# Two changes of order in the weight stream: home slabs two places later, four adaLN slabs used inside the input projection

### What is the reference?

```python
for i in range(DEPTH):
    mod = (jax.nn.silu(cond) @ prm['w_ada'][i] + prm['b_ada'][i])[:, None, :]
    sh1, sc1, g1, sh2, sc2, g2 = jnp.split(mod, 6, axis=-1)
    h = rmsnorm(x, prm['norm_g'][i, 0]) * (1.0 + sc1) + sh1
    y = mixer_of_layer_i(h)      # i = 0: hyena_mixer, below
    x = x + g1 * y
    h = rmsnorm(x, prm['norm_g'][i, 1]) * (1.0 + sc2) + sh2
    x = x + g2 * hier_moe(h, ...)

def hyena_mixer(h, w_in, b_in, ...):
    u = short_conv3(h @ w_in + b_in, conv_w, conv_b).astype(jnp.float32)
    v, x1, x2 = jnp.split(u, 3, axis=-1)
    ...
    z = x1 * fft_long_conv(v, k_hat[:, 0], skip[0])
    z = x2 * fft_long_conv(z, k_hat[:, 1], skip[1])
    return z.astype(h.dtype) @ w_out + b_out

def hier_moe(h, w_rg, w_re, w1, w3, w2):
    ...
    hid = jax.nn.silu(jnp.einsum('nd,xdf->nxf', xt, w1)) * jnp.einsum('nd,xdf->nxf', xt, w3)
    y = jnp.einsum('nxf,xfd->nd', hid * combine[..., None].astype(hid.dtype), w2)
```

### Which lines change?

In each layer the four home slabs, with the wait ahead of them, come behind the first two slabs of the layer's experts in SyncE's order; before they came ahead of them. In layer 0 slabs 0 to 3 of adaLN map 2 move up in the stream, one each behind `w_in` slabs 4, 6, 8 and 10, and TensorE uses them behind tiles 9, 13, 17 and 21 of the input projection; the later uses of maps 2 and 3 move up in the Hyena stage accordingly. Home slabs take no place in the ring, and the count of ring slabs ahead of map 2's slab 4 stays the same.

```diff
-    before = [ada(0) + among("w_in", 12, 1, 0, KD, 2, 1.25) + ada(2) + ada(3) + ada(4) + pieces("w_out", 4) + ada(5),
+    w_in = among("w_in", 12, 1, 0, KD, 2, 1.25)
+    for k in range(4):
+        w_in.insert(w_in.index(("w_in", 4 + 2 * k)) + 1, ("ada", 2, k))
+    before = [ada(0) + w_in + ada(2, 4) + ada(3) + ada(4) + pieces("w_out", 4) + ada(5),
...
-        for what in before[i] + [("first", i)] + experts + [("further", i)]:
+        for what in before[i] + experts[0:2] + [("first", i)] + experts[2:] + [("further", i)]:
...
                 project(bank[m % 4][:, 0:NT], "w_in", m, "win_mm",
                         ready=(lambda k: h_ready(0, k)) if m == 0 else None)
+                if m in (9, 13, 17, 21):
+                    ada(2, (m - 9) // 4, (m - 9) // 4 + 1)
             pe.wait_ge(s("up_ready"), 24)
...
             to_rows(0)
-            ada(2, 0, 1)
+            ada(2, 4, 5)
             forward(0)
             to_rows(1)
-            ada(2, 1, 5)
+            ada(2, 5, 8)
             forward(1)
             inverse(0)
-            ada(2, 5, 8)
-            ada(3, 0, 3)
+            ada(3, 0, 4)
             to_rows(2)
             ada_turned(2)
-            ada(3, 3, 4)
+            ada(3, 4, 5)
             forward(2)
             inverse(1)
-            ada(3, 4, 8)
+            ada(3, 5, 8)
             ada(4, 0, 2)
```

### What did one profiled run look like?

The page is one execution under the profiler, slowest core; times in us unless marked ns, Lnnn a source line. Parts: engine busy times, 40 slices in busy tenths (PEclk is TensorE's granted clock), DMA queues, the critical chain, the costliest instruction groups (busy, mean ns, idle before and its releaser), DMA issues.

```text
span 1398.0 us, 17305 instructions
## 1 busy us (share of the span) xinstructions
PE 1343.8 (96%) x7140; PEld 743.5 (53%) x7140; DVE 473.5 (34%) x1067; ACT 286.2 (20%) x514; POOL 32.1 (2%) x30
## 2 busy tenths in 40 slices
PE   9999999999988899999999988999999999999996
PEld 4786585444434688775444424854444356444433
DVE  3787514111114797624112113141111144111113
ACT  3311024111103122224111103241111035111102
POOL 0001310000000000010000000100000000000000
PEclk9999999999999999999999999999999999999999
DMA  9997999999999995789999999889999998999995
GB/s 384 420 398 271 421 420 414 428 427 427 428 428 418 422 406 227 264 357 407 428 426 428 428 428 419 349 364 414 427 428 428 427 419 359 407 426 428 427 427 210
DMA packets 55654, 554.37 MB, mean 397 GB/s; under 512 B 6097, under 2 KB 8081, under 8 KB 9233
## 3 DMA queue, kind: packets, MB, share of 16 engines
q1 hardware_dynamic: 53792, 551.19, 94.7%
q10 hardware_dynamic: 1778, 2.01, 0.4%
HBM read 551.08 MB, written 2.10 MB: 396 GB/s over the span
## 4 chain that ended last, share of the span: by engine, by line
PE 79%; DMA 16%; DVE 2%; ACT 1%; SPq 1%; issue 0%; POOL 0%; DVEq 0%; POOLq 0%
PE bank L773 26%; PE bank L719 14%; PE bank L797 13%; DMA ring<-in_moe_w 10%; PE bank L738 5%; DMA ring<-in_w_ada 4%; PE bank L756 4%; PE bank L679 3%; PE bank L565 2%; DMA ring<-in_hy_w_in 2%; PE bank L693 2%; PE bank L549 1%; PE bank L1022 1%; PE bank L906 1%; PE bank L629 1%; PE bank L623 1%
## 5 line engine op out<-in xcount | busy, mean ns | idle before, releaser
L773 PE MATMUL bank<-ring,hT 128*64 128x512 f32 x1024 | 225.3, 594 | 0.0
L773 PE MATMUL bank<-ring,arena 128*64 128x512 f32 x896 | 199.6, 595 | 22.3 <-DMA ring<-in_moe_w 22.3
L797 PE MATMUL bank<-ring,arena 128*64 128x512 f32 x896 | 198.5, 595 | 0.0
L1533 DVE TENSOR_TENSOR rows<-rows,bank 128x512 f32<-128x512 f32 x32 | 22.0, 688 | 456.5 <-PE bank L773 456.5
L773 PEld LDWEIGHTS bank<-ring,hT 128*64 128x64 f32 x1024 | 72.1, 137 | 139.3 <-issue 137.6
L773 PEld LDWEIGHTS bank<-ring,arena 128*64 128x64 f32 x896 | 63.8, 137 | 150.7 <-issue 128.3
L797 PEld LDWEIGHTS bank<-ring,arena 128*64 128x64 f32 x896 | 61.7, 137 | 116.9 <-issue 115.2
L1552 DVE SCALAR_TENSOR_TENSOR yv_rest<-bank,arena,yv_big 128x512 fp32r<-128x512 f32 x64 | 48.0, 750 | 199.9 <-ACT yv_big L1221 199.9
L719 PE MATMUL bank<-hT,ring 128*128 128x256 f32 x512 | 112.0, 380 | 0.3 <-DMA ring<-in_hy_w_in 0.3
L719 PEld LDWEIGHTS bank<-hT,ring 128*128 128x128 f32 x512 | 96.6, 190 | 15.1 <-issue 2.2
L1221 ACT ACTIVATE yv_big<-bank,arena 128x512 fp32r<-128x512 f32 x64 | 44.0, 688 | 281.0 <-PE bank L797 281.0
(11 more groups left out here) (227 smaller groups left out, 1375.8 us busy)
## 6 DMA issues: line engine op xcount, KB each, us to landing
ring<-in_moe_w SPq DMA_DIRECT2D x152, 2048.0 KB, 18.5
ring<-in_w_ada SPq DMA_DIRECT2D x96, 1024.0 KB, 14.8
ring<-in_moe_w SPq DMA_DIRECT2D x48, 1024.0 KB, 23.6
arena<-in_moe_w SPq DMA_DIRECT2D x16, 1024.0 KB, 14.6
arena<-in_moe_w SPq DMA_DIRECT2D x8, 2048.0 KB, 9.7
ring<-in_hy_w_in SPq DMA_DIRECT2D x12, 1024.0 KB, 27.3
ring<-in_hy_w_out SPq DMA_DIRECT2D x4, 1024.0 KB, 14.0
ring<-in_gla_w_v SPq DMA_DIRECT2D x4, 1024.0 KB, 26.2
```

The lines of the kernel that those rows point to most:

```text
L773: last = mm(bank[4 + kind][SLOTS * e:SLOTS * e + SLOTS, :], x[:, k, at:at + SLOTS], w[:, kk, e, :], start=k == 0, stop=k == KD - 1)
L797: last = mm(bank[6 + q // 2][SLOTS * e:SLOTS * e + SLOTS, :], hidT[:, f, SLOTS * e:SLOTS * e + SLOTS], w[:, ff, e, :], start=f == 0, stop= ...
L1533: tt(sil[:], sil[:], bank[5][:], ALU.mult).then_inc(s(pre + "hid_ready"), 1)
```

### How fast was the old version?

| | |
|---|---|
| median of three runs | 1402.98 us |
| profiled execution: its time, its span | 1400.19 us, 1398.0 us |
| TensorE busy | 1343.8 us, 96% |
| HBM read | 551.08 MB, 396 GB/s over the span |
| chain that ended last | PE 79%, DMA 16%, DVE 2% |
| TensorE's wait for expert slabs at L773 | 22.3 us in 19 waits |
| SyncE's waits ahead of the first home slabs (L462) | 7.0 us in layer 0, 24.3 us in layer 2 |

### Faster or slower?

The edit hardly moved the run time (+0.20%).

The changed kernel takes 1405.09 us (median of 12 runs) beside 1403.30 us for the kernel before in the same sessions. The ratio on record is 1.0020, with a 95% interval of 1.0011 to 1.0028. That is 2.8 us slower (1.5 to 3.9 us), so it stands at the edge of 0.2% and clearly above zero; the plain difference of the two medians, 1.8 us, lies inside that interval. The profiled execution has a span of 1402.8 us, against 1398.0 us.

The account below looks back on a forecast made before the run. It took the stream of slabs to bound the kernel; +4.2 us on TensorE's path, -2.7 us given back and -1 us of lead kept made +0.5 us, so 1403.5 us, between 1399.8 and 1406.6 us.

Parts of the forecast that it names:

- The leads are lost again before TensorE could use them: Layers 0 and 2: up to 9.8 us and 4.9 us of early transfers were expected to be lost before TensorE could use them.
- The hole at the end of the input projection: Stream at 250 GB/s in 20 us, ring full; four slabs used early would let four more be fetched, up to 9.8 us.
- the eight expert slabs: Behind the home slabs, issued over 29.55 us in layer 0, 30.20 us in layer 2, one per output projection slab TensorE releases.
- What bounds the kernel here is the stream: Slab transfers near 428 GB/s, 2.45 us per 1 MB, set the time; TensorE waits only late in each layer's experts.
- About 1 us can be kept in layer 0: Of the stream's lead, only about 1 us would survive in layer 0, where the dip in transfers is shallow.
- +4.2 us in the input projection, 2.7 us given back: Four adaLN slabs add 4.2 us on TensorE's path; smaller groups behind the inverses return 2.7 us, at 0.89 us a slab.
- the 1.06 us of its row: The time of a single adaLN slab on TensorE, taken for each of the four inside the input projection.
- The slab taken out ahead of the second transform: Would return nothing, since that transform already waits 0.71 us for VectorE.
- The change leaves what may be issued as it was: Near the end of the eight expert slabs' stretch, what may be issued follows from TensorE's progress alone, unaltered by the change.

### Why the prediction held, and why its sum was too small

The forecast was 1403.5 us, between 1399.8 and 1406.6 us: 0.5 us over the kernel before, the sum of 4.2 us of work added on TensorE's path, 2.7 us given back and 1 us of the stream's lead kept. Measured were 1405.09 us, by the ratio 2.8 us over the kernel before. The range, 6.8 us wide, held the time; the sum was 2.3 us too small.

**The main cause.** The kernel became slower because TensorE, and not the stream, sets when layer 0's output projection begins, and the change put 4.7 us of work into the input projection, where TensorE is never idle, and took 2.6 us out of a later stage. From the first tile of the input projection to the first transform, TensorE's chain grew from 86.54 us to 91.23 us. The later groups of adaLN slabs gave back 1.72 and 0.86 us. From the first tile of the input projection to the start of the output projection, the three kernels in which TensorE uses the slabs at their old places need 142.7 to 143.0 us, the four with the early slabs 144.8 to 145.2 us: 2.1 to 2.2 us. With the early slabs alone, and the home slabs at their old place, the kernel was 2.0 us slower (0.7 to 3.4 us). The second part is 1.3 us in layer 3, from the later place of the home slabs. Together that is 3.4 us, inside the measured 1.5 to 3.9 us.

**"The leads are lost again before TensorE could use them": right.** The prediction said that the transfers would be bound by the places that TensorE frees, so that a stream that came early would only wait longer. The hole at the end of the input projection rose from 250 to 367 GB/s, and the stream then stood idle elsewhere: 251 GB/s in place of 397 from 204 to 220 us. Of the eight expert slabs that the prediction had wait for TensorE's output projection, four do; two go out at once and two wait for adaLN slabs. Much of the lead also went earlier than forecast, and not to TensorE: from 130 to 140 us the rate was 250 GB/s in place of 429, with the ring full again, and SyncE waited 10.3 us for VectorE to use the last slab of its adaLN map 1. In two kernels the lead is worth nothing that the times show. With the four slabs fetched and released but not multiplied, the lead was all there and TensorE's cost was gone, and the kernel took 1.0000 times the time of before (0.9990 to 1.0010), not 5 us less; TensorE began the output projection 1.7 us earlier, and the loss in layer 3, below, took 1.6 us back. With the stream held back until the first transform, 3.5 MB behind the changed kernel's at 140 us, the kernel took the changed kernel's time, 1.0020 times that of before.

**"What bounds the kernel here is the stream": not in layer 0.** The 3.5 MB are 8 us of transfers, and they changed nothing. Near the end of layer 3, where the chain goes through 28 us of transfers, a stream that had lost 0.5 MB, 1.2 us, did cost 1.3 us.

**"About 1 us can be kept in layer 0": wrong.** Nothing kept is seen. TensorE's waits for expert slabs in layer 0 are 5.6 us before and after the change, and 5.0 us with the stream held back. The kernel with the stream held back was no slower than the one with the lead, though the intervals, over 1 us to either side, would not show 1 us by themselves.

**"+4.2 us in the input projection, 2.7 us given back": right in kind, small errors of size.** It measured 4.7 and 2.6 us. In the chain of waits each single slab takes 1.00 us among the projection tiles, against 5.29 / 6 = 0.88 us in a group of six, and the projection's own pieces take 84.43 us in place of 83.72, 0.7 us more. So a slab that stands alone costs 4.7 / 4 = 1.17 us, where the prediction took the 1.06 us of its row. The slab taken out ahead of the second transform returned nothing, as forecast: that transform's wait for VectorE grew from 0.71 to 1.57 us. A slab uses four tiles of 32 columns, a projection tile all 128. The Trainium skill, "TensorEngine Tiling (Array Packing)", Key Properties, says that changing the tiling mode drains TensorE; the trace agrees in direction, with 0.3 us more for a slab that stands alone between projection tiles (1.17 us) than for one in a group of six (0.88 us); that a drain is what takes them, no run here shows.

**"The change leaves what may be issued as it was": wrong in layer 3.** The prediction had rows of layers 0 and 2 for this step and none of layer 3. The entry of the home slabs in the stream is also where one ring place is left empty when the count of slabs is odd, so that the 2 MB pairs of expert slabs begin on an even place. With the entry two slabs later, an expert slab came to share its pair of places with layer 3's pooling slab, and the next slab for that pair had to wait until the experts had begun: it was issued at 1180.7 us and not at 1154.0 us. With the home slabs moved and nothing else the kernel took 1.0015 times the time of before (1.0005 to 1.0025), and its trace loses 1.3 us in the last wait for expert slabs. With the empty place put back ahead of those two slabs it took 0.9999 times (0.9990 to 1.0008).

So the sum, +0.5 us, missed three terms of the same sign: 0.5 to 0.6 us on TensorE's path, 1 us of lead that wasn't kept, and 1.3 us in layer 3. That the range held the time is due in part to its width: the third term was not foreseen at all.

TensorE's busy share says nothing of the change: it is 96% before and after. The Trainium skill, "Perfetto Trace Analysis", Identifying the Most-Contended Engine, says that TensorE's busy share is not a good measure of how close one is to the roofline, because its instructions are pipelined. The trace agrees that they overlap: a projection matmul has a mean of 380 ns in the profile before, but 384 of them take 83.72 us in the chain, 218 ns each. The steps of the chain were what could be added up.

What stays open: the times alone don't separate the whole change (1.0020) from the whole change with the empty place put back (1.0019). That the layer 3 part adds to the other one in full is read from the traces: the last wait is 1.3 us longer with the empty place moved and 0.04 us longer with it put back. The two parts, 2.1 and 1.3 us, fit the times of all seven changed kernels within their intervals.

### What carries over to other kernels?

In a stream through a ring, a hole that is filled is worth something only if no later place makes the stream wait for the consumer again; look for the next stretch in which the transfers had already caught up, and ask who frees the places there. Work moved into a stage where the consumer is never idle costs its full price at once (4.7 us here), while the stage that it leaves gives back only what wasn't filling a wait (2.6 us). When the order of a stream changes, compare the ring place of every slab before and after, the padding included, and not only of those that moved.

### What did the runs show that was not expected?

- A single profile wanders by as much as the effect: the home order with the empty place put back ended 1.6 us later than the kernel before in its profile, though its times are the same (0.9999). Differences were read only where they recur: beside the 27.99 us of the kernel before, layer 3's last wait is longer by 1.28 to 1.57 us in all four kernels that have the moved empty place, and by 0.04 to 0.22 us in the three other changed ones.
- In one profile, that of the whole change with the empty place put back, TensorE's granted clock was 0.74 of 2.4 GHz on average from 1164 to 1176 us, where the others show 1.00; from 1169.6 to 1175 us it was 0.51, the lower level of 1.2 GHz. Just before, it had run short matmuls and waits; an equal group of four small matmuls took 0.88 us late in that stretch and 0.52 us early in it. It cost this profile 2.6 us.
